# The diagonal of the gated attention's scores, computed as an eighth level on TensorE

**Profiler page.** One profiled execution on the slowest core, in us unless ns is written; L12 is line 12 of the kernel. 1 busy time (PEld: TensorE's weight loads), 2 busy tenths in 40 slices (PEclk: granted clock), 3 DMA queues, 4 the chain that ended last, 5 costly groups with the idle time before them and its releaser, 6 DMA issues. The chain is left out here.

```text
span 2066.8 us, 28968 instructions
## 1 busy us (share of the span) xinstructions
PE 2047.2 (99%) x11360; PEld 1679.6 (81%) x11360; DVE 1416.8 (69%) x2121; ACT 982.2 (48%) x1323; POOL 222.9 (11%) x391
## 2 busy tenths in 40 slices
PE   9999999999999999999999999999999999999998
PEld 8788788878887888888888888888788888888886
DVE  6687568656856698766657766666566668766477
ACT  5444544454444447655546545445333334433343
POOL 3000000000000013245301111111100000000000
PEclk9999999999999999999999999999999999999999
DMA  6144252425142524477665786786978666766664
GB/s 187 54 121 118 66 168 58 133 62 174 52 123 62 184 71 155 142 215 221 201 225 197 258 323 242 269 287 233 318 238 274 194 193 226 239 196 194 193 221 156
DMA packets 244328, 374.34 MB, mean 181 GB/s; under 512 B 18032, under 2 KB 119504, under 8 KB 244192
## 3 DMA queue, kind: packets, MB, share of 16 engines
q1 hardware_dynamic: 213536, 275.82, 41.2%
q0 software_dynamic: 30656, 96.67, 14.0%
HBM read 272.81 MB, written 99.61 MB: 180 GB/s over the span
## 5 line engine op out<-in xcount | busy, mean ns | idle before, releaser
L1754 DVE TENSOR_TENSOR w_lo<-w_b,w_hi 128x1024 fp32r<-128x1024 f32 x142 | 173.6, 1224 | 164.1 <-ACT w_hi L1721 163.9
L1721 ACT ACTIVATE w_hi<-raw 128x1024 fp32r<-128x1024 f32 x142 | 150.1, 1059 | 228.0 <-PE main L71 93.5
L1754 DVE TENSOR_TENSOR w_lo<-raw,w_hi 128x1024 fp32r<-128x1024 f32 x142 | 173.6, 1224 | 103.0 <-ACT w_hi L1721 102.9
L1721 ACT ACTIVATE w_hi<-w_b 128x1024 fp32r<-128x1024 f32 x142 | 150.0, 1057 | 161.6 <-PE aux L71 77.2
L69 PE MATMUL main<-xT_lo,w_hi 128*128 128x512 f32 x512 | 210.5, 411 | 0.0
L71 PE MATMUL main<-xT_hi,w_hi 128*128 128x512 f32 x512 | 200.1, 391 | 0.0
L70 PE MATMUL main<-xT_hi,w_lo 128*128 128x512 f32 x512 | 199.7, 390 | 0.0
L1130 DVE TENSOR_TENSOR w_lo<-raw,w_hi 128x1024 fp32r<-128x1024 f32 x114 | 138.9, 1223 | 88.3 <-ACT w_hi L805 86.7
L69 PE MATMUL sc<-x_lo,w_hi 128*128 128x512 f32 x448 | 174.4, 389 | 2.2 <-DVE z L2171 2.2
L69 PE MATMUL main<-x_lo,w_hi 128*128 128x512 f32 x448 | 174.4, 389 | 0.3 <-DVE z L2171 0.3
L71 PE MATMUL main<-x_hi,w_hi 128*128 128x512 f32 x448 | 174.3, 389 | 0.0
(11 more groups left out here) (300 smaller groups left out, 4481.3 us busy)
## 6 DMA issues: line engine op xcount, KB each, us to landing
raw<-in_w_in_dram SPq DMA_DIRECT2D x80, 512.0 KB, 3.8
h_dram<-z SPq DMA_DIRECT2D x64, 512.0 KB, 3.8
raw<-h_dram SPq DMA_DIRECT2D x112, 256.0 KB, 2.7
w_b<-h_dram SPq DMA_DIRECT2D x112, 256.0 KB, 2.7
h_dram<-h_s SPq DMA_DIRECT2D x48, 512.0 KB, 3.7
raw<-in_w_out_dram SPq DMA_DIRECT2D x32, 512.0 KB, 3.7
raw<-in_w_ff_dram SPq DMA_DIRECT2D x32, 512.0 KB, 6.3
w_b<-in_w_ff_dram SPq DMA_DIRECT2D x32, 512.0 KB, 5.0
```

The source lines that it names most:

```text
L1721: act.activation(hi, slot_tile(ff, m), ACT.Copy).then_inc(ff.hi_done, 1)
L1754: dve.tensor_tensor(lo, slot_tile(ff, m), hi.bitcast(F32), ALU.subtract).then_inc(ff.lo_done, 1)
```

**Old kernel.**

| what | value |
|---|---|
| time, median of 3 (lowest to highest) | 2068.0 us (2066.86 to 2070.61) |
| time of the profiled execution / its span | 2068.52 us / 2066.8 us |
| PE busy | 2047.2 us (99%), 11360 products |
| weight loads (PEld) busy | 1679.6 us (81%) |
| DVE busy | 1416.8 us (69%), 2121 instructions |
| ScalarE (ACT) busy | 982.2 us (48%) |
| granted TensorE clock, mean | 0.999 |

**Computes.**

```python
b = jnp.cumsum(a_, axis=2)
diff = b[:, :, :, None, :] - b[:, :, None, :, :]
decay = jnp.exp(jnp.where(causal[:, :, None], diff, -jnp.inf))
scores = jnp.einsum('bhik,bhjk,bhijk->bhij', q_, k_, decay)
o_intra = jnp.einsum('bhij,bhjv->bhiv', scores, v_)
```

**Patch.** The elementwise product of queries and keys goes, and with it the one-column sums. In their place stands an eighth level: plain keys by plain queries, 64 by 64, once for each half of the chunk, in the 64 columns of PSUM that were free (448 to 511). VectorE then multiplies the diagonal 64x64 blocks by the identity, one instruction for each half and both heads, instead of one for each head. A block of `probs` that the old instruction had filled with zeros (keys 64 to 127, queries 0 to 63) is now set to zero once for each block of tokens.

```diff
-                for l in range(7):
-                    if l == 0:
+                for l in range(8):
+                    if l in (0, 7):
                         k_side = kT[:, hp, tok]
...
-                    for part in range(2 if l < 6 else 1):
+                    for part in range(1 if l == 6 else 2):
                         keys = slice(64 * part, 64 * part + 64)
                         for e in range(2):
                             head = slice(64 * e, 64 * e + 64)
-                            ins = pe.matmul(sc[e][keys, 64 * l:64 * l + 64], k_side[head, keys],
-                                            q_lev[head, l, 64 * c:64 * c + 64], start=True, stop=True)
-                for part in range(2):
-                    keys = slice(64 * part, 64 * part + 64)
-                    for e in range(2):
-                        head = slice(64 * e, 64 * e + 64)
-                        ins = pe.matmul(sc[e][keys, 448:449], gate[head, hp, CH * c + 64 * part:CH * c + 64 * part + 64],
-                                        ones[head, 0:1], start=True, stop=True)
-                        if part == 1:
-                            ins.then_inc(sc_done[e], 1)
+                            if l == 7:
+                                queries = qT[head, hp, CH * c + 64 * part:CH * c + 64 * part + 64]
+                            else:
+                                queries = q_lev[head, l, 64 * c:64 * c + 64]
+                            ins = pe.matmul(sc[e][keys, 64 * l:64 * l + 64], k_side[head, keys], queries,
+                                            start=True, stop=True)
+                            if l == 7 and part == 1:
+                                ins.then_inc(sc_done[e], 1)
...
-                dve.tensor_tensor(gate[:, hp, :], qT[:, hp, :], kT[:, hp, :], ALU.mult)
...
-                    steps.mark(dve.tensor_scalar(probs[:, CH * e:CH * e + CH], ident[:, :], sc[e][:, 448:449],
-                                                 None, ALU.mult))
-                steps.settle()
+                if hp == 0 and c == 0:
+                    dve.memset(level_view(probs[64:128, :], 64)[:, :, 0:64], 0.0)
+                for part in range(2):
+                    keys = slice(64 * part, 64 * part + 64)
+                    steps.mark(dve.tensor_tensor(level_view(probs[keys, :], 64)[:, :, keys], sc_banks[keys, :, 448:512],
+                                                 ident[keys, keys].unsqueeze(1).to_broadcast([64, 2, 64]), ALU.mult))
```

**Forecast.** TensorE, busy 99% of the span, was taken to bound the kernel where the change acts. The sum was 2068.0 + 1.6 (columns) - 0.5 (waits given back) = 2069.1 us; predicted 2069 us, between 2066 and 2072, no change at 0.84.

**Effect.** About level: a run takes 0.17% more time than it did.

The changed kernel takes 2071.82 us (median of 20 runs, 2067.71 to 2075.18), the kernel before 2068.38 us (median of 20 runs, 2065.35 to 2073.96). The ratio is 1.0017 with a 95% interval of 1.0011 to 1.0023: slower by 3.4 us (the difference of the medians; 2.3 to 4.8 us by the interval), clear of noise, and inside 0.2% by the median, though the interval reaches a little beyond. The spans of the two profiled executions differ by less (2066.8 and 2068.3 us), since what follows the last chunk's scores, mostly the feed-forward, which the change does not touch, differs the other way (2066.8 - 769.3 = 1297.5 and 2068.3 - 773.5 = 1294.8 us).

The account below looks back on a forecast made before the run.

Parts of the forecast that it names:

- TensorE's columns: Last four products of each chunk stream 64 columns instead of one on TensorE: 0.05 us for each of 32 chunks, 1.6 us.
- The two multiplications by the identity: VectorE's masking of the diagonal: two of 0.288 us become two of the same 128 elements a partition, taken for equal.
- VectorE taken to be almost all off the path: No large TensorE wait ends with the masking of scores, so VectorE's net saving of about 5 us hardly counts.
- VectorE's saving: Eight products of queries and keys go, 5.5 us; about 5 us net, of which 0.5 us of waits reaches the path.
- The way to slower: Multiplication takes longer from PSUM, masking ends later, `attend` waits 0.1 to 0.2 us in 32 chunks: about 2074 us; slower 0.08.

**Why the prediction was right, and where it was not.**

The forecast was 2069 us, 1.1 us more than before, within 2066 to 2072 us and inside 0.2%. The time, 2071.8 us, came out within that range, near its upper end, and 3.4 us above the kernel before. That it lies inside is in part luck: more than half of the loss came from VectorE, to which the prediction gave none. The main cause is that VectorE finishes masking the scores later: with its new form of masking alone, and TensorE's products as before, the kernel took 4.1 us more (2.3 to 6.0 us by the interval).

- **TensorE's columns, 1.6 us: right.** The estimate was that about half of a level of eight products is weight loading, which the one-column products pay too, and that 64 columns add 0.05 us for each of the 32 chunks. The step from the second level to the next large product grew from 0.86 to 0.91 us, and with the 64 columns alone the span from the first to the last chunk's scores grew by 1.7 us in the trace (time 1.9 us, 0 to 3.7 us). The runs show that the one-column products had cost about half of a level; that this half is weight loading was not shown.
- **The two multiplications by the identity taken as equal to the old ones: wrong, and the main cause.** The prediction set them equal since each has 128 elements a partition. One alone is equal, 289 against 288 ns. The pair is not: 0.61 us instead of 0.49, because the second, on partitions 64 to 127, starts only when the first, on partitions 0 to 63, has ended, 0.31 us after its start instead of 0.21. With the new form alone, TensorE's products as before, the ratio was 1.0020 (1.0011 to 1.0029), and the span of the scores was longer by 3.2 us. With two tensors on all 128 partitions the pair took 0.48 us, and with the changed kernel's pair spread over all 128 partitions the span of the scores fell from 668.2 to 666.1 us (663.8 before) and the ratio from 1.0017 (1.0011 to 1.0023) to 1.0008 (0.9999 to 1.0017), so that the return stands on the trace. So VectorE's later masking is the main cause (2.7 of the 4.4 us by trace, beside 1.7 us for the columns), and this split its larger part, 2.1 us by trace. The smaller part is that VectorE now waits for both heads ahead of the first multiplication, which starts 0.11 us later for it: in the third chunk 1.27 us behind the scores with the new masking alone, against 1.16 before, and 1.32 against 1.21 with the columns. Its cost in time was not measured alone.
- **VectorE taken to be almost all off the path, since no wait of TensorE ended with the masking: wrong.** The list that was read counts a wait only after the product before has ended. The weight loads of the same kernel did wait for the masking, four times and 1.2 us in all. Seen from start to start, the kernel before stepped 0.30 us from the last large product to the fourth chunk's values in the first head pair, where other chunks step 0.23: it was at the edge. Between the third and the fourth masking VectorE has a convolution and no pause, so its delays add up there: 0.05 us for the third chunk's columns, 0.11 us for both heads, and twice 0.12 us for the two pairs, 0.40 us in all. TensorE itself comes 0.10 us later, by the columns of two chunks, and the remaining 0.30 us made the step 0.60 us. The same sum fits the other kernels: 0.30 + 0.05 - 0.10 = 0.25 us with the columns alone (measured 0.25 to 0.26), 0.30 + 0.11 + 0.24 = 0.65 us with the new masking alone (0.65 to 0.67), and 0.30 + 0.16 - 0.10 = 0.36 us with the changed kernel's pair on all partitions (0.35 to 0.39 in three blocks; 0.68 in the other, with a single delay in the masking). Four such steps, one a block, are 1.2 us of loss. The sums of squares of the second head pair, three times within the span of the scores, stepped 0.40 to 0.45 us before and 0.66 to 0.76 us after, another 0.9 us, and the fourth chunk of that pair about 0.15 us more in three of the four blocks. Most other chunks hide the delay.
- **VectorE's saving, 0.5 us of waits given back: not seen.** The prediction had about 5 us less work for VectorE; its busy time fell by 2.0 us, since 32 longer pairs take back 32 x 0.12 = 3.8 us of the 5.5 us. Putting the removed product of 8 x 0.68 us back into the changed kernel gave 1.0022 (1.0013 to 1.0031) against 1.0017 (1.0011 to 1.0023), and 0.2 us by trace; neither is clear of noise. VectorE's waits for the scores grew instead, from 17.4 us before to 23.2 us in the changed kernel; with the product put back they were 20.7 us, so that by these single traces about half of the 5.5 us went there, and where the rest went was not followed.
- **The way to slower that the prediction named is the one that happened, for another reason and at half its price.** It had the multiplication take longer from PSUM, so that the masking ends later and the values come 0.1 to 0.2 us later in each of 32 chunks, for 2074 us. The masking did end later, by 0.12 us for the pair and 0.11 us for both heads, though one multiplication takes no longer (289 against 288 ns), and only the chunks without slack pass it on.

**What to carry to other kernels.**

Where two engines take turns, look for the places where the busy engine's step from start to start is already a little longer than its neighbours': there the other engine has no slack, and 0.1 us counts, while an elementwise operation of 0.7 us elsewhere does not. When small operations of VectorE follow one another, compare the distance between their starts, not the duration of one, and keep neighbours on the same partitions: here two full-height multiplications that also write zeros were cheaper than two exact half-height ones (0.49 against 0.61 us for the pair). And look at a wait list for the weight loads as well as for the products.

**What the runs showed of the hardware.**

- Two neighbouring VectorE operations of 0.29 us overlap when both cover 128 partitions (0.48 or 0.49 us for the pair, with a scalar or with two tensors), and do not when the first covers partitions 0 to 63 and the second 64 to 127 (0.61 us). The state update, two instructions of 0.35 us on the same two halves, takes 0.70 us in the kernel before, likewise without overlap. The Trainium skill has this on the page "VectorE: DVE Perf Modes", section "Two Vector instructions with no wait between them": an instruction whose input or output begins in another group of 32 partitions than the last one in the same memory is held until all earlier ones have finished; the page calls this a model. The traces agree: 0.31 us from start to start in the halves, the first one's duration of 0.28 us and 0.03 us, against 0.21 us at full height.
- VectorE's first multiplication follows 1.16 us behind the start of a chunk's scores when it waits for one head, and 1.27 us when the waits for both heads stand ahead of it, with the same products on TensorE.
- On TensorE a group of eight instructions of 64x64 weights with one column costs, by estimate, more than half of one with 64 columns: 0.07 against 0.12 us, worked out as 0.116 us (40 instructions from 769.32 to 769.90 us) less the 0.05 us that the change added.
